# Decode-state outer products of a RetNet layer: from TensorE matmuls to a DMA broadcast, ScalarE and VectorE

## The edit

TensorE no longer makes the outer product. ScalarE stores the 16 rows of v of a head to a scratch tensor in DRAM, and SyncE loads one row at a time spread over all 128 partitions into one of three buffers. ScalarE multiplies the state by the decay in place, at the end of the chunk before the one that uses it. VectorE adds v times a column of k, in two instructions of 512 columns, one for each half of dk; k's columns come from two more small transposes at each head, scaled by 1/16 on VectorE. GpSimd's masking of k is gone. `sample_q(0)` now stands ahead of `sample_state(0)` on VectorE.

```diff
@@ tensor_program
-            def outer(w):
-                h = w // NS
-                (p0, free0), (p1, free1) = take(('su', w), X), take(('su', w), Y)
-                need((km_pool, w + 1))
-                need((sp_act, 3 * h + 2))
-                held(pe.matmul(p0, kmb[w % 2][:, 0:128], vsb[h % 2][:], start=True, stop=True), free0)
-                held(pe.matmul(p1, kmb[w % 2][:, 128:256], vsb[h % 2][:], start=True, stop=True), free1).then_inc(su_full, 1)
...
-                            proj(n, order(n)[2 * c], {5: (km_pool, g + 1), 6: (qs_pool, n_qs(g))})
+                            proj(n, order(n)[2 * c], {6: (qs_pool, n_qs(g))})
...
-                        outer(g)
                         ret_out(g)
...
-                        sample_T(('q', n // 4), qkb[n // 4 % 2], 2, (qkb_dve, n // 4 + 1))
+                        sample_T(('q', n // 4), qkb[n // 4 % 2], 4, (qkb_dve, n // 4 + 1))
@@ scalar_program
+            def sample_decay(w):
+                s = stu[w % 4][:]
+                act.activation(s, s, AF.Copy, scale=g1[w // NS])._wait_ge(st_ld[w % 4], 16 * (w // 4 + 1)).then_inc(dec_act, 1)
...
+                        if h > 0:
+                            act.wait_ge(vs_st, 16 * h)
+                        act.activation(vsb[:], src, AF.Copy).then_inc(sp_act, 1)
...
+                act.wait_ge(sp_act, 3 * h + 2)
+                act.dma_start(out=vscr[h], in_=vsb[:]).then_inc(vs_st, 16)
...
                     if n == 0 and c == 3:
                         sample_in(0)
+                    if 0 <= g + 1 < NG:
+                        sample_decay(g + 1)
@@ vector_program
             def sample_state(w):
-                s = stu[w % 4][:].rearrange("p a b -> p (a b)")
-                dve.wait_ge(su_full, w + 1)
-                dve.scalar_tensor_tensor(s, s, g1[w // NS], pair, ALU.mult, ALU.add)._wait_ge(st_ld[w % 4], 16 * (w // 4 + 1)).then_inc(ss_dve, 1)
+                h, u = divmod(w, NS)
+                if u == 0:
+                    dve.wait_ge(kTs_dve, h + 1)
+                dve.wait_ge(vb_ld[w % 3], 16 * (w // 3 + 1))
+                dve.wait_ge(dec_act, w + 1)
+                for dt in range(2):
+                    s = stu[w % 4][:, dt, :]
+                    ins = dve.scalar_tensor_tensor(s, vbc[w % 3][:], kTs[h % 2][:, dt, u:u + 1], s, ALU.mult, ALU.add)
+                ins.then_inc(ss_dve, 1)
...
+                dve.tensor_scalar(kTs[h % 2][:], v3(bankb[Z][:, 2 * NS:4 * NS], 2), 1.0 / 16.0, None, ALU.mult)._wait_ge(strn_full, no + 1).then_inc(kTs_dve, 1)
+                dve.tensor_copy(qTs[:], v3(bankb[Z][:, 0:2 * NS], 2)).then_inc(strn_dve, 1)
...
+                    if n == 1 and c == 0:
+                        sample_q(0)
                     if g >= 0:
                         sample_state(g)
                         ret_stats(g)
@@ gpsimd_program
-            def sample_key(w):
...
-                pool.tensor_scalar(kmb[w % 2][0:NS, :], qkb[h % 2][:, 256:512], dk16[:, u:u + 1], 1.0, ALU.mult, ALU.mult)._wait_ge(qkb_dve, h + 1).then_inc(km_pool, 1)
@@ sync_program
+            def load_v(w):
+                if w >= NG:
+                    return
+                h, u = divmod(w, NS)
+                if w >= 3:
+                    sp.wait_ge(ss_dve, w - 2)
+                sp.wait_ge(vs_st, 16 * (h + 1))
+                sp.dma_start(out=vbc[w % 3][:], in_=vscr[h, u].partition_broadcast(128)).then_inc(vb_ld[w % 3], 16)
...
+                    if g == 0:
+                        load_v(0)
+                        load_v(1)
                     load_state(g + 3)
+                    load_v(g + 2)
```

More of the change, by code:

```diff
@@ L55, in _consts @@
     c['dmask'] = dm.reshape(128, NS * NS)
-    c['dk16'] = (np.eye(NS, dtype=f32) / 16.0)
     gl = [float(np.exp(f32(128.0) * lg[h])) for h in range(H)]
@@ L64 @@
     'cosT': [128, T], 'sinT': [128, T], 'cs_s': [NS, 128], 'sn_s': [NS, 128], 'causal': [128, 128],
-    'dmask': [128, NS * NS], 'dk16': [NS, NS],
+    'dmask': [128, NS * NS],
 }
@@ L87, in build_program @@
     x1scr = nc.dram_tensor("x1scr", [16, 128, D], F32).ap()
+    vscr = nc.dram_tensor("vscr", [H, NS, 512], BF16).ap()
     with ExitStack() as es:
@@ L148, in build_program @@
         csn = at("csn", b0, [NS, 256], F32)
-        dk16 = at("dk16", b0 + 1024, [NS, 16], F32)
         dmk = at("dmk", b0 + 1088, [128, NS, NS], BF16)
@@ L157, in build_program @@
         qkb = [at(f"qkb{i}", b0 + 7744 + 1024 * i, [NS, 512], BF16) for i in range(2)]
-        vsb = [at(f"vsb{i}", b0 + 9792 + 1024 * i, [128, 512], BF16) for i in range(2)]
-        kmb = [at(f"kmb{i}", b0 + 11840 + 512 * i, [128, 256], BF16) for i in range(2)]
+        vbc = [at(f"vbc{i}", b0 + 9792 + 1024 * i, [128, 512], BF16) for i in range(3)]
+        vsb = at("vsb", b0 + 20608, [NS, 512], BF16)
+        kTs = [at(f"kTs{i}", b0 + 21632 + 128 * i, [128, 2, NS], F32) for i in range(2)]
         qTs = at("qTs", b0 + 12864, [128, 2, NS], BF16)
@@ L214, in build_program @@
         xs_ld = sem("xs_ld")
+        vs_st = sem("vs_st")
+        vb_ld = [sem(f"vb_ld{i}") for i in range(3)]
         st_ld = [sem(f"st_ld{i}") for i in range(4)]
@@ L227, in build_program @@
         sp_full = sem("sp_full")
-        su_full = sem("su_full")
         spos_full = sem("spos_full")
@@ L251, in build_program @@
         s1_act = sem("s1_act")
+        dec_act = sem("dec_act")
         son_act = sem("son_act")
@@ L264, in build_program @@
         qTm_dve = sem("qTm_dve")
+        kTs_dve = sem("kTs_dve")
         strn_dve = sem("strn_dve")
@@ L293, in build_program @@
         yt_pool = sem("yt_pool")
-        km_pool = sem("km_pool")
-        zero_pool = sem("zero_pool")
         srstd_pool = sem("srstd_pool")
@@ L375, in bank_read @@
                 return sp_act, 3 * a[0] + 3 if a[0] < H else 2 * a[0] + H + 2
-            done = {'sg': sg_act, 'sc': sc_dve, 'kT': kd_act, 'pu': s_dve, 'su': ss_dve, 'po': on_act,
+            done = {'sg': sg_act, 'sc': sc_dve, 'kT': kd_act, 'pu': s_dve, 'po': on_act,
                     'spos': sop_dve, 'sy': sy_dve, 'fl': fl_act, 'set': set_dve}[k]
@@ L944, in sample_rope @@
                 if h == 0:
-                    dve.wait_ge(sc_ld, 48)
+                    dve.wait_ge(sc_ld, 32)
                 else:
@@ L949, in sample_rope @@
                     dve.wait_ge(sgt_pool, h - 1)
-                    dve.wait_ge(km_pool, NS * (h - 1))
                     dve.wait_ge(strn_full, strn_no[('q', h - 2)] + 1)
@@ L965, in sample_q @@
                     dve.wait_ge(dm_ld, 16)
-                dve.tensor_copy(qTs[:], v3(bankb[Z][:, 0:2 * NS], 2))._wait_ge(strn_full, no + 1).then_inc(strn_dve, 1)
+                dve.tensor_scalar(kTs[h % 2][:], v3(bankb[Z][:, 2 * NS:4 * NS], 2), 1.0 / 16.0, None, ALU.mult)._wait_ge(strn_full, no + 1).then_inc(kTs_dve, 1)
+                dve.tensor_copy(qTs[:], v3(bankb[Z][:, 0:2 * NS], 2)).then_inc(strn_dve, 1)
                 if h >= 2:
@@ L1049, in vector_program @@
                         sample_rope(n // 4)
-                    if n == 1 and c == 0 or n % 4 == 0 and 0 < n < NU and c == 3:
+                    if n % 4 == 0 and 0 < n < NU and c == 3:
                         sample_q(n // 4)
@@ L1244, in gpsimd_program @@
             load_x(2)
-            for i in range(2):
-                step(pool.memset(kmb[i][:], 0.0))
-                step(pool.memset(vsb[i][:], 0.0))
             step(pool.memset(mhalf[:], -0.5))
-            pool.sem_inc(zero_pool, 1)
             pool.memset(onesb[:], 1.0).then_inc(ones_pool, 1)
@@ L1272, in gpsimd_program @@
                         scaled(g + 1)
-                        sample_key(g + 1)
                     if n % 4 == 1 and n > 4 and c == 1:
@@ L1395, in sync_program @@
             sp.dma_start(out=csn[:, 128:256], in_=di['sn_s']).then_inc(sc_ld, 16)
-            sp.dma_start(out=dk16[:], in_=di['dk16']).then_inc(sc_ld, 16)
             sp.wait_ge(slab_ld[1], 16)
```

## The computation

```python
def _retention_block(q, k, v, s0, lg):       # sample: L = 1
    ...
    cross = jnp.exp((idx[:, None] + 1.0) * lg[None, :])
    o = o + jnp.einsum('bihd,bhde->bihe', q, s0) * cross[None, :, :, None]
    k_dec = k * jnp.exp((L - 1.0 - idx)[:, None] * lg[None, :])[None, :, :, None]
    s1 = jnp.exp(L * lg)[None, :, None, None] * s0 + jnp.einsum('bjhd,bjhe->bhde', k_dec, v)
    return o, s1
...
    k = _rotary(k.reshape(B, L, RET_HEADS, RET_DK).astype(jnp.float32), pos) * (RET_DK ** -0.5)
```

## The kernel as it stood

| | |
|---|---|
| median of 3 runs | 1207.88 us (1203.39 to 1210.01) |
| profiled execution | 1203.98 us, span of its slowest core 1202.4 us |
| TensorE busy | 1080.9 us (90%) |
| VectorE busy | 754.6 us (63%) |
| ScalarE busy | 446.2 us (37%) |
| GpSimd busy | 529.2 us (44%) |
| granted TensorE clock | 0.968 of full speed |
| cores | 1188.7 to 1202.4 us |

### Its profile

The page is one execution under the profiler, slowest core; times in us unless marked ns, Lnnn a source line. Parts: engine busy times, 40 slices in busy tenths (PEclk is TensorE's granted clock), DMA queues, the critical chain, the costliest instruction groups (busy, mean ns, idle before and its releaser), DMA issues.

```text
span 1202.4 us, 16516 instructions; the slowest of 8 cores (1188.7 to 1202.4 us)
## 1 busy us (share of the span) xinstructions
PE 1080.9 (90%) x5501; PEld 491.3 (41%) x5610; DVE 754.6 (63%) x1150; ACT 446.2 (37%) x651; POOL 529.2 (44%) x707
## 2 busy tenths in 40 slices
PE   4599998999899989859868989999999997999996
PEld 1244443444344434324323444444444443444442
DVE  1166666666666666837558756655567638655587
ACT  0255565655556556424212243333300322433200
POOL 4066666665666566625222212433332106543332
PEclk9889999999999999999989999999999998999998
DMA  9969897579766886998877779444453843343322
GB/s 155 200 181 232 209 252 195 180 192 236 205 195 184 214 205 201 174 242 166 189 192 164 187 145 182 94 71 71 71 124 139 153 79 71 76 75 62 79 103 110
DMA packets 103061, 187.97 MB, mean 156 GB/s; under 512 B 40112, under 2 KB 48592, under 8 KB 96560
## 3 DMA queue, kind: packets, MB, share of 16 engines
q1 hardware_dynamic: 77072, 98.69, 30.0%
q0 software_dynamic: 8496, 54.66, 28.5%
q10 hardware_dynamic: 17408, 33.56, 7.7%
HBM read 172.14 MB, written 61.01 MB: 194 GB/s over the span
## 4 chain that ended last, share of the span: by engine, by line
PE 71%; DVE 10%; DMA 8%; issue 5%; POOL 4%; SPq 1%; ACT 1%; DVEq 0%; ACTq 0%; POOLq 0%
PE ps L685 17%; PE ps L551 10%; PE ps L641 9%; PE ps L434 9%; PE ps L432 7%; PE ps L445 7%; DMA sb_stu<-st 3%; DMA sb_R<-x 2%; PE ps L484 2%; DMA sb_slab<-w 2%; DVE sb_ropet L913 2%; PE ps L473 2%; DVE sb_R L988 1%; DVE sb_lstt L989 1%; POOL sb_lmvt L1171 1%
## 5 line engine op out<-in xcount | busy, mean ns | idle before, releaser
L685 PE MATMUL ps<-sb_XT,sb_slab 128*128 128x512 bf16 x998 | 231.1, 381 | 14.4 <-ACT sb_gvs L844 9.3
L685 PEld LDWEIGHTS ps<-sb_XT,sb_slab 128*128 128x128 bf16 x1024 | 98.1, 98 | 122.6 <-ACT sb_gvs L844 9.8
L1327 POOL TENSOR_TENSOR sb_YT<-sb_gelu,sb_mixt 128x512 bf16<-128x512 f32 x64 | 81.2, 1270 | 139.4 <-DVE sb_mixt L1132 131.9
L432 PE MATMUL ps<-sb_XT,sb_slab 128*128 128x512 bf16 x498 | 123.3, 389 | 16.1 <-DMA sb_slab<-w 12.0
L434 PE MATMUL ps<-sb_slab,sb_XT 128*128 128x512 bf16 x498 | 125.1, 393 | 4.4 <-DMA sb_slab<-w 3.3
L926 DVE SCALAR_TENSOR_TENSOR sb_stu<-sb_stu,ps 128x1024 f32<-128x1024 f32 x64 | 78.0, 1219 | 75.3 <-PE ps L516 56.1
L445 PE MATMUL ps<-sb_slab,sb_XT 128*128 128x512 bf16 x495 | 122.0, 387 | 0.8
L551 PE MATMUL ps<-sb_slab,sb_gTi 128*128 128x512 bf16 x498 | 116.3, 387 | 5.1 <-DMA sb_gTi<-gscr 2.9
L741 ACT ACTIVATE sb_s1b<-sb_stu 128x1024 bf16<-128x1024 f32 x64 | 67.6, 1057 | 134.1 <-DVE sb_stu L926 132.8
L551 PE MATMUL ps<-sb_slab,sb_YT 128*128 128x512 bf16 x502 | 110.7, 379 | 4.7 <-DVE sb_tanh L1143 2.4
L641 PE MATMUL ps<-sb_slab,sb_XT 128*128 128x512 bf16 x500 | 112.1, 382 | 1.7 <-DVE sb_R L988 1.1
(11 more groups left out here) (153 smaller groups left out, 1735.3 us busy)
## 6 DMA issues: line engine op xcount, KB each, us to landing
sb_slab<-w POOLq DMA_DIRECT2D x47, 1024.0 KB, 13.3
sb_stu<-st SPq DMA_DIRECT2D x64, 512.0 KB, 6.5
ss<-sb_stu ACTq DMA_DIRECT2D x64, 512.0 KB, 5.5
gscr<-sb_gt SPq DMA_DIRECT2D x64, 128.0 KB, 6.4
sb_R<-x SPq DMA_DIRECT2D x16, 512.0 KB, 5.4
x1scr<-sb_R SPq DMA_DIRECT2D x16, 512.0 KB, 4.1
sb_R<-x1scr SPq DMA_DIRECT2D x16, 512.0 KB, 4.1
y<-sb_R SPq DMA_DIRECT2D x16, 512.0 KB, 2.7
```

What stands on the lines that cost most here:

```text
L432: ins = pe.matmul(pt, col[s % 6][:, i, k, :], XT[:, b, k, :], start=(k == 0), stop=(k == 7))
L685: ins = pe.matmul(pt, col[sl % 6][:, t, k, :], XT[:, 2 * hf + bl, k, :], start=(k == 0), stop=(k == 7))
L1327: pool.tensor_tensor(YT[:, 4 * u[1] + u[2], 512 * u[3]:512 * u[3] + 512], gelu[q % 3][:], mixt[q % 2][:], ALU.mult).then_inc(yt_pool, 1)
```

## Timing with the edit

Run time went up by 4.0%.

| | before | after |
|---|---|---|
| median | 1205.64 us (1202.48 to 1210.01, 4 runs) | 1254.45 us (1248.73 to 1260.46, 4 runs) |
| span of the profiled slowest core | 1202.4 us | 1247.2 us |
| TensorE busy | 1080.9 us | 1068.1 us |
| VectorE busy | 754.6 us | 811.5 us |
| ScalarE busy | 446.2 us | 497.4 us |

The ratio is 1.0403, with a 95% interval of 1.0341 to 1.0465: the change makes the kernel slower by 4.0%, some 49 us. Nearly all of it lies in the stage that the change touches: GpSimd's last product with the gate starts at 582.0 us before and at 624.0 us after, 42.0 of the 44.8 us between the two profiled spans.

What follows compares the result with a forecast made beforehand. The prediction took TensorE to pace the 64 chunks: 1207.9 us, minus 25.8 for the outer products, plus 8 at the start, plus 7 for slower additions, gives 1197 us, between 1183 and 1216.

Steps and rivals of the forecast that it cites:

- The saving, 25.8 us for TensorE without the outer products: In 60 of the 64 chunks TensorE sets the pace; dropping the matmul pair saves 0.43 us each, 25.8 us.
- ScalarE's extra microsecond a chunk fits in its idle time: In each chunk, ScalarE's added work of about a microsecond was to fit in its idle time, with no cost in the sum.
- The pair of additions at about 2.0 us: VectorE's two additions beside busy GpSimd: about 2.0 us a pair, making masked scores late in some rotary chunks, +7 us.
- The rival with additions of 1.21 us each: Additions wait for GpSimd; VectorE's rotary chunks reach 7.5 us, costing 22 us over 32 chunks; start 13 us: 1217 us, chance 0.25.
- The broadcasts after the start: Loads of v in later chunks: no term in the sum; only late arrival at the start was counted.
- The start, +8 us: First chunk: ScalarE waits for the first state ahead of the keys, and v's broadcast arrives late: +8 us.

## Looking back

### Why the prediction was wrong

The forecast was 1197 us, faster than before. The kernel took 1254.45 us, 4.0% slower than before (1.0341 to 1.0465).

**The main cause** is two costs, each worth more than the saving when the other is away. One is a loop through three engines: VectorE's two additions were stretched by GpSimd (2.18 us a pair, where one instruction had taken 1.22 us), and ScalarE's bf16 copy, the next state's decay and the next chunk's keys stood behind them, so that TensorE waited 96.1 us for the keys, against 2.1 us before. The other is the 64 broadcasts of v, some of which landed after VectorE needed them. Against the kernel before, four kernels show both costs and how they overlap:

| | with the broadcasts | without the broadcasts |
|---|---|---|
| slow additions, decay ahead of the keys | 1.0403 (the change) | 1.0195 |
| additions from PSUM, decay behind the gate | 1.0210 | 0.9746 |

Without broadcasts, the loop takes the kernel from 0.9746 to 1.0195, 4.5% or 54 us. With the loop opened, the broadcasts take it from 0.9746 to 1.0210, 4.6% or 56 us. Together they cost 6.6%, 79 us, and not 110: an engine that is late for its own reasons hardly notices a late transfer. VectorE waited 14.1 us for v in the changed kernel, and 52.9 us once the loop was open (core 0 of both). That is why taking away either cost left the kernel 2% slower than before. It is also why the decay alone could be moved behind the gate without any gain in time (ratio 1.0364): eight chunks within a head fell from 62.2 to 56.8 us, and the wait for v rose from 19.6 to 59.1 us.

Two things limit the 56 us. In both kernels with additions from PSUM, TensorE's next scores also wait for the additions, a wait that the changed kernel does not have; how much of the 56 us needs it was not measured. And the metric is the slowest core: with the loop open, the median core of the profiled executions loses 41 us to the broadcasts. In three of the four kernels v is not in the sample states; the sizes of the instructions are those of the change.

Point by point:

- **The saving, 25.8 us for TensorE without the outer products: right.** With both costs away, the kernel ran at 0.9746 (0.9710 to 0.9782), 31 us below the kernel before, and eight chunks within a head took 53.7 us against 57.8 us. That is 0.51 us a chunk, of which 0.43 us are the matmul pair; the rest was not taken apart.
- **"ScalarE's extra microsecond a chunk fits in its idle time": this step failed.** It was judged by ScalarE's idle total, and not by what stands behind the instruction. With only the decay added to the kernel before, TensorE still making the outer products, the kernel took 1228.39 us, a ratio of 1.0156 (1.0105 to 1.0208). TensorE waited 32 times 0.6 us for the keys. In the changed kernel, with VectorE 1 us later, the waits for the keys summed to 96.1 us, 18.5 us of them in the first chunk.
- **The pair of additions at about 2.0 us: nearly right in size, wrong in the path: this step failed.** It measured 2.18 us. With one operand in PSUM it was 1.40 us (743 ns median each, 752 ns at most) beside the same GpSimd work. The prediction priced it by the masked scores in chunks with rotary products, +7 us. What it delayed was ScalarE's copy, in chunks with values, where the loop took 8.5 us against TensorE's 6.7. The rival with additions of 1.21 us each, 2.42 us a pair, forecast 1217 us by the same mistaken path.
- **GpSimd is stretched as well: not in the prediction.** Its 128 x 256 product for q had a median of 673 ns before and 1120 ns after. The Trainium skill's "SBUF — State Buffer", section "SBUF: two separate sides", says that the shared pair of ports is an exclusive lock, held for the whole instruction by whichever starts first. The trace agrees: VectorE's pair took 1.83 us beside one such product, which took 1.19 us, and 3.14 us beside three products, of 1.27, 1.72 and 1.12 us. What the stretched products cost by themselves was not measured.
- **The broadcasts after the start were put at nothing, without a reason: this step failed too.** Only the late arrival of the first one was in the sum. With the stores of v they added 9313 packets to 103,061. Removing them from the changed kernel alone gave 2.1% of the kernel before (1.0403 to 1.0195). The DMA engines were busy for 0.81 of the stage even before the change. An addition followed the issue of its v by 15.7 us in the median, and the transfers of v landed 7.5 us after issue in the median but 16.7 us at most, on the slowest core. So most came in time and the slow ones did not: the v of chunk 14 was issued at 172.6 us, landed 16.4 us later and held VectorE for 3.4 us.
- **The start, +8 us: about right.** The fifth chunk's keys came 5.6 us later than before on core 0, and 8 us later in the median of the cores. The decay alone, in the kernel before and without any broadcast, delays them at least as much (94.8 us against 87.7 on core 0). Moving the decay behind the gate did not cure it: VectorE then waited up to 18.6 us for the first v.

What stays open: whether the broadcasts hurt by their traffic or by being issued late. With both edits to the loop, issuing each of them ahead of the state's load gave a ratio of 1.0120 (1.0035 to 1.0205) against 1.0210 (1.0158 to 1.0262), and it made GpSimd wait 34.1 us for the stores of its products. Those intervals overlap. The slowest transfer of v took 26.6 us with this order and 25.5 us without, so late issue is not the whole of it; how much of that length is the broadcasts' own traffic is not known. Fewer or smaller packets with the same order were not tried.

### What to carry to other kernels

An engine's idle share does not say whether an instruction fits: write down what stands behind it in program order and when the slowest other engine needs that, and add up the whole loop (here 1.2 + 3.1 + 1.1 + 0.6 + 1.1 + 0.5 us and the hand-overs between them, 8.5 us in all, against 6.7 us of TensorE's work). When work leaves TensorE for VectorE, an operand that was in PSUM often becomes a second one in SBUF; look at what GpSimd does in those microseconds. And when one suspected cost is taken away and nothing changes, take away a second one before clearing the first: of two costs of 54 and 56 us, taking away one alone gave back less than half.

### What the runs showed of the hardware that was not expected

- VectorE's addition of 128 x 512 with a pointer scalar took 734 ns at least with both tensors in SBUF, and 733 ns at least with one in PSUM. The operand's place costs nothing by itself. The stretch, to 1164 ns in the median and 1766 ns at most, comes with GpSimd's company: on the slowest core the 25 additions with none of GpSimd's products of 128 x 256 or 128 x 512 beside them took at most 752 ns, and the other 103 took 1165 ns in the median.
- A long wait costs more than its length. With both edits and the broadcasts, TensorE waited 6.10 us in one chunk of core 0. Behind the wait eight matmuls took 3.62 us, where eight take 1.89 us:

```profile
308.99 0.39 PE L458 MATMUL ps<-sb_qT,sb_kT 128*128 128x128 bf16 x2 [6.10 <-DVE sb_stu L929]
...
309.39 3.62 PE L446 MATMUL ps<-sb_slab,sb_XT 128*128 128x512 bf16 x8
...
313.98 1.89 PE L433 MATMUL ps<-sb_XT,sb_slab 128*128 128x512 bf16 x8
```

The granted clock (third number from the end) was 0.50 in the four microseconds from 307 us, the lower of its two levels, 1.2 and not 2.4 GHz, and 1.00 again from 315 us:

```profile
307.00:311.00 4.00, 2.01 (x8) 1.01 (x9) 2.20 (x4) 1.51 (x2) 0.90 (x3) 0.50 0.90 305
311.00:315.00 4.00, 3.65 (x12) 1.15 (x11) 3.04 (x8) 3.93 (x8) 1.17 (x2) 0.71 0.97 214
315.00:319.00 4.00, 4.00 (x25) 1.76 (x24) 3.90 (x8) 2.53 (x4) 1.86 (x5) 1.00 0.96 268
```

Over the 480 us from 80 to 560 us the clock of that kernel was 0.93 on core 0, its slowest, and 0.94 to 0.96 on the others. With the broadcasts gone it was 0.99 on core 0 and 0.98 to 1.00 on the others. The rows of core 0, with the DMA share and GB/s at the end:

```profile
80.00:560.00 480.00, 409.62 (x2073) 180.70 (x2113) 302.43 (x517) 309.68 (x420) 260.09 (x371) 0.93 0.85 210
```

```profile
80.00:560.00 480.00, 452.49 (x2366) 204.72 (x2412) 343.81 (x572) 333.31 (x448) 282.40 (x400) 0.99 0.84 225
```

The first is with the broadcasts, the second without them. The lower rate of the first, 210 GB/s, is that of the one core that waited most: the other cores move 217 to 224 GB/s with the broadcasts, and the eight cores 217 to 225 GB/s without them.
